# Block 2 compression: 32 offsets dealt to four groups of 32 array columns, folded by one product

**Profile.** The page is one execution under the profiler, slowest core; times in us unless marked ns, Lnnn a source line. Parts: engine busy times, 40 slices in busy tenths (PEclk is TensorE's granted clock), DMA queues, the critical chain, the costliest instruction groups (busy, mean ns, idle before and its releaser), DMA issues. The chain is left out here.

```text
span 3622.0 us, 53852 instructions
## 1 busy us (share of the span) xinstructions
PE 3415.3 (94%) x21888; PEld 2655.3 (73%) x21888; DVE 1914.6 (53%) x3275; ACT 1416.8 (39%) x2319; POOL 56.0 (2%) x44
## 2 busy tenths in 40 slices
PE   8898899999999998899999999999989999899898
PEld 6676578788876775687888878756677788566686
DVE  6643444577557444434676372257555542467454
ACT  6322433344344223323444233455543332555532
POOL 0010000000000110000000000000000000000000
PEclk9999999999999999899999999999999999899999
DMA  4222242222332213232223253112143342132242
GB/s 150 74 72 78 94 145 100 88 96 89 115 125 85 63 46 147 102 107 85 96 99 107 80 174 104 73 56 79 56 142 124 123 143 76 41 97 65 107 142 75
DMA packets 105381, 354.89 MB, mean 98 GB/s; under 512 B 12416, under 2 KB 12800, under 8 KB 102336
## 3 DMA queue, kind: packets, MB, share of 16 engines
q1 hardware_dynamic: 105152, 351.70, 28.4%
HBM read 306.96 MB, written 38.80 MB: 95 GB/s over the span
## 5 line engine op out<-in xcount | busy, mean ns | idle before, releaser
L225 PE MATMUL banks<-h_high,weights_high 128*128 128x512 f32 x2464 | 1004.1, 407 | 42.7 <-DVE weights_low L218 16.9
L226 PE MATMUL banks<-h_low,weights_high 128*128 128x512 f32 x2464 | 978.0, 397 | 0.0
L227 PE MATMUL banks<-h_high,weights_low 128*128 128x512 f32 x2464 | 976.4, 396 | 0.0
L225 PEld LDWEIGHTS banks<-h_high,weights_high 128*128 128x128 f32 x2464 | 471.4, 191 | 162.5 <-DVE weights_low L218 23.6
L227 PEld LDWEIGHTS banks<-h_high,weights_low 128*128 128x128 f32 x2464 | 471.6, 191 | 104.6
L226 PEld LDWEIGHTS banks<-h_low,weights_high 128*128 128x128 f32 x2464 | 472.6, 192 | 98.2 <-issue 3.3
L1595 ACT CAST weights_high<-ring 128x1024 fp32r<-128x1024 f32 (+1 forms) x128 | 144.5, 1132 | 498.1 <-PE banks L227 470.2
L218 DVE TENSOR_TENSOR weights_low<-ring,weights_high 128x1024 fp32r<-128x1024 f32 x140 | 172.7, 1233 | 304.5 <-ACT weights_high L213 303.0
L1641 DVE TENSOR_TENSOR weights_low<-ring,weights_high 128x1024 fp32r<-128x1024 f32 (+1 forms) x128 | 169.1, 1324 | 309.4 <-ACT weights_high L1595 309.4
L213 ACT CAST weights_high<-ring 128x1024 fp32r<-128x1024 f32 x140 | 146.5, 1046 | 425.6 <-PE banks L227 418.6
L1768 ACT CAST weights_high<-ring 128x1024 fp32r<-128x1024 f32 (+1 forms) x116 | 132.6, 1143 | 337.3 <-PE banks L227 337.3
(11 more groups left out here) (445 smaller groups left out, 5116.2 us busy)
## 6 DMA issues: line engine op xcount, KB each, us to landing
ring<-in_in SPq DMA_DIRECT2D x136, 512.0 KB, 3.8
ring<-in_up SPq DMA_DIRECT2D x88, 512.0 KB, 3.2
x<-in_gates SPq DMA_DIRECT2D x64, 512.0 KB, 3.9
ring<-in_gates SPq DMA_DIRECT2D x64, 512.0 KB, 3.5
ring<-in_down SPq DMA_DIRECT2D x32, 704.0 KB, 4.1
ring<-in_out SPq DMA_DIRECT2D x32, 512.0 KB, 3.2
ring<-in_branch SPq DMA_DIRECT2D x16, 768.0 KB, 4.4
stored<-g_spill SPq DMA_DIRECT2D x16, 768.0 KB, 4.5
```

Of the source, the lines that this page charges most:

```text
L225: pe.matmul(bank, core.wh[:, half, w], high, start=start, stop=False)
L226: pe.matmul(bank, core.wh[:, half, w], low, start=False, stop=False)
L227: return pe.matmul(bank, core.wl[:, half, w], high, start=False, stop=stop)
```

**Old kernel.**

- median of 3 runs: 3617.95 us (3616.01 to 3624.97)
- the profiled execution's own time: 3623.81 us
- its span in the profile: 3622.0 us
- mean granted clock of TensorE: 0.965
- granted clock, 2297 to 2325 us: 1.00
- TensorE matmul busy: 3415.3 us (94%)
- VectorE busy: 1914.6 us (53%)
- ScalarE busy: 1416.8 us (39%)
- compression products (L2323), records: 256

**Computes.**

```python
CMP_LEN, CMP_STRIDE, CMP_HIDDEN = 32, 16, 128
n_cmp = (S - CMP_LEN) // CMP_STRIDE + 1
tok = (jnp.arange(n_cmp) * CMP_STRIDE)[:, None] + jnp.arange(CMP_LEN)[None, :]

def compress(x_tok, pe, w1, w2):          # x_tok: (B, S, 64), w1: (32*64, 128), w2: (128, 64)
    blocks = (x_tok[:, tok] + pe).reshape(B, n_cmp, CMP_LEN * x_tok.shape[-1])
    return jax.nn.silu(blocks @ w1) @ w2

kc = compress(kc_tok, pe_k, wc1_k, wc2_k)
vc = compress(vc_tok, pe_v, wc1_v, wc2_v)
```

**Modification.** The products of offset `j` go to output partitions, and so array columns, `32*(j % 4)` onwards; every group accumulates eight offsets. The placed windows are padded from 31 to 32 columns an offset, with zeros. ScalarE copies the four partial sums (128x128) instead of applying SiLU. VectorE builds `folds`, the 128x32 sum of the four 128x32 column blocks of the identity, and a product with it adds the four parts and turns the result, where two transposes stood. SiLU is then applied by ScalarE as it moves that result from PSUM to SBUF, where VectorE copied it.

```diff
+    folds, halves = tmp[:, 2, 2 * P:2 * P + 32], tmp[:, 2, 2 * P + 64:3 * P]
...
             def compressed(j):
                 for half in range(2):
-                    lo = 64 * half
-                    mm = pe.matmul(banks[(7, 4)[half]][0:N_CMP, 0:P], placed[lo:lo + 64, j * N_CMP:(j + 1) * N_CMP],
-                                   w1[lo:lo + 64, j * P:(j + 1) * P], start=(j == 0), stop=(j == CMP_LEN - 1))
+                    lo, row = 64 * half, 32 * (j % 4)
+                    mm = pe.matmul(banks[(7, 4)[half]][row:row + 32, 0:P], placed[lo:lo + 64, j * 32:(j + 1) * 32],
+                                   w1[lo:lo + 64, j * P:(j + 1) * P], start=(j < 4), stop=(j >= CMP_LEN - 4))
...
-                        pe.wait_ge(sems["hid_silu"], half + 1)
-                        pe.transpose(banks[5 + half][:, 0:N_CMP], hidden_t[0:N_CMP, half, :], core.eye[0:N_CMP, 0:N_CMP])\
+                        pe.wait_ge(sems["hid_parts"], half + 1)
+                        pe.matmul(banks[5 + half][:, 0:32], hidden_t[:, half, :], folds, start=True, stop=True)\
                             .then_inc(sems["hid_turned"], 1)
...
-                if n == 32:
-                    for half in range(2):
-                        act.wait_ge(sems["hid_mm"], half + 1)
-                        act.activation(hidden_t[0:N_CMP, half, :], banks[(7, 4)[half]][0:N_CMP, 0:P], ACT.Silu)\
-                            .then_inc(sems["hid_silu"], 1)
...
+            def hidden_units(n):
+                for half in range(2):
+                    if n == 32:
+                        act.wait_ge(sems["hid_mm"], half + 1)
+                        act.copy(hidden_t[:, half, :], banks[(7, 4)[half]][:, 0:P]).then_inc(sems["hid_parts"], 1)
+                    if n == 33:
+                        act.wait_ge(sems["hid_turned"], half + 1)
+                        act.activation(hidden[:, half, 0:N_CMP], banks[5 + half][:, 0:N_CMP], ACT.Silu).then_inc(sems["hid_out"], 1)
...
             for n in range(count):
-                if n != 32:
-                    act.wait_ge(sems["projected"], n + 1)
-                else:
-                    beside(n)
-                    act.wait_ge(sems["projected"], n + 1)
+                hidden_units(n)
+                act.wait_ge(sems["projected"], n + 1)
...
-                if n != 32:
-                    beside(n)
+                beside(n)
...
-                    own(dve.tensor_tensor(placed[:, 0:CMP_LEN * N_CMP].rearrange("p (j n) -> p j n", j=CMP_LEN), windows,
-                                          pos.to_broadcast([P, CMP_LEN, N_CMP]), ALU.add))
+                    by_place = placed.rearrange("p (j n) -> p j n", j=CMP_LEN)
+                    own(dve.tensor_tensor(by_place[:, :, 0:N_CMP], windows, pos.to_broadcast([P, CMP_LEN, N_CMP]), ALU.add))
+                    own(dve.memset(by_place[:, :, N_CMP:32], 0.0))
+                    own(dve.tensor_tensor(halves, core.eye[:, 0:64], core.eye[:, 64:P], ALU.add))
+                    own.settle()
+                    own(dve.tensor_tensor(folds, halves[:, 0:32], halves[:, 32:64], ALU.add))
                     own.tell(sems["placed"])
                 if n == count - 1:
-                    for half in range(2):
-                        dve.wait_ge(sems["hid_turned"], half + 1)
-                        dve.tensor_copy(hidden[:, half, 0:N_CMP], banks[5 + half][:, 0:N_CMP]).then_inc(sems["hid_out"], 1)
                     own.settle()
```

More of the change, by code:

```diff
@@ L2235, in project2 @@
                "fv_out", "sv_mm", "sv_out", "vs_mm", "vs_out", "mem_squared", "mem_sum", "mem_rooted", "mem_inverted", "mem_spread",
-               "mem_normed", "mk_mm", "mk_out", "mv_mm", "mv_out", "placed", "hid_mm", "hid_silu", "hid_turned", "hid_out", "cmp_mm",
+               "mem_normed", "mk_mm", "mk_out", "mv_mm", "mv_out", "placed", "hid_mm", "hid_parts", "hid_turned", "hid_out", "cmp_mm",
                "f_biased", "f_exped", "own", "own_act", landed=landed) as (block, sems):
```

**Forecast.** The prediction took TensorE to bound the compression stretch: 10.2 us saved in four blocks, less 0.5 us for the full products replacing the transposes, gives 9.7 us, so 3608.3 us, between 3605 and 3613.

**Effect.** Run time stayed within half a per cent, down by 0.24%.

| | before | after |
|---|---|---|
| median of 12 runs each | 3623.5 us | 3614.44 us |
| lowest to highest | 3616.01 to 3630.32 us | 3603.41 to 3622.06 us |
| ratio, 95% interval | | 0.9976 [0.9965, 0.9988] |
| profiled execution, span | 3622.0 us | 3613.2 us |
| mean granted clock | 0.965 | 0.964 |

The changed kernel is 0.24% faster: 0.0024 x 3623.5 = 8.7 us, by the interval 4.3 to 12.7 us. (The twelve runs of the kernel before include the three of the first table, whose median was 3617.95 us.)

A forecast was written before the change was run, and what follows sets the result against it.

The forecast's parts named there:

- TensorE bounds this stretch, so the block is added to the end: Compression blocks stand between projection products, so their time, 14.5 us for four blocks, counts in full.
- Two streams give 57 ns, four 27, so eight should give 13.5; a block takes 1.06 us: Compression blocks: time per record falls as more streams overlap; each block drops from 3.62 us, 10.2 us saved in all.
- The rival, that no more than four streams overlap: Main rival for the size: 27 ns a compression record stay, 7 us are saved (3611 us); no separate chance given.
- The full products of the fold cost 0.25 us more a layer: In each layer, two full products, 128 rows deep, replace two transposes (0.24 us); 0.5 us added in all.
- VectorE's and ScalarE's new work is off the path: Both engines mostly wait in the compression stretch, so their added work was given no cost.
- Four strips on the same rows exclude one another: Compression blocks: row-half overlap breaks too, 107 ns a record, 6.9 us a block, kernel some 3631 us; slower had chance 0.05.
- 3608.3 us, between 3605 and 3613: Whole kernel's forecast time and range; gain just under 0.3%, chances 0.33 faster by more, 0.62 within 0.3%, 0.05 slower.

**Why the forecast was right about the block and missed the time.**

**The main cause: the eight tiles that the change lets run at the same time.** A tile is one half of the array's rows crossed with one strip of 32 columns; the kernel before kept two of them busy. Each block of 64 product records between two projection products fell from 3.62 to 1.08 us, four times, 10.1 us in all. Nothing else in the change is seen to move the time: with padding, fold and moved SiLU kept, but the strips used one after another, the kernel took 0.9997 times the time before (0.9987 to 1.0006), though effects of a microsecond or two would not show in that interval. The blocks follow one rule. A record occupies its tile for about 107 ns, as long as its weight load takes in the trace, and the records are spread over the tiles in use; some 0.2 us come on top for entry and exit. A block with 256 records on the same eight tiles took 3.70 us, 2.62 us more for 192 more records: 13.6 ns each, 109 ns for a tile.

| tiles in use | kernel | 64 x 107 ns / tiles | block, measured |
|---|---|---|---|
| 2 | before | 3.42 us | 3.62 us |
| 4 | two strips at a time | 1.71 us | 1.87 us |
| 4 | four strips on one row half | 1.71 us | 1.88 us |
| 8 | after the change | 0.86 us | 1.08 us |

The Trainium skill, "TensorEngine Tiling (Array Packing)", section "Available Configurations", lists 64x32 as a mode of eight independent tiles, and under "Key Properties" it says that different tiles can load weights and multiply in parallel. The traces agree, up to all eight.

**"TensorE bounds this stretch, so the block is added to the end": right.** With every offset computed four times (256 records a block) and the strips one after another the blocks grew by 30.7 us and the kernel by 31 us (25 to 37); with the same work and the four strips by turns, by 4.6 us and 5.8 us (2.2 to 9.4). In the pair of profiles one seventh of the gain looked given back (10.1 us less in the blocks, 8.8 us less in the span). One seventh of the 30.7 us would leave 26 us; the interval just reaches that, but nothing asks for it.

**"Two streams give 57 ns, four 27, so eight should give 13.5; a block takes 1.06 us": right, 1.08 us.** A stream is the records of one tile. (The 57 ns hold the entry and exit of the block, the 27 ns do not; without them two tiles give 53 ns.) The step from four to eight was carried over from products of block 1 on 64x64 tiles and was the open one. The rival, that no more than four streams overlap, would have left blocks of 1.9 us; it falls.

**"The full products of the fold cost 0.25 us more a layer": mis-sized.** The fold's two products of 128 rows stand where two transposes stood. From the start of the projection product ahead to the start of that behind it is 0.59 us instead of 0.57, where projection products follow each other by 0.23 us: breaking their row cost 0.34 us before and 0.36 us now, so 0.02 us more a layer and not 0.25. Without that term the forecast difference would have been 10.2 us, as in the blocks.

**"VectorE's and ScalarE's new work is off the path" (padding, folding matrix, copies and SiLU): right**, within the interval of the run with the strips one after another, which kept them all.

**"Four strips on the same rows exclude one another" (the way to slower): wrong.** With one row half alone and all four strips in use the block takes 1.88 us, not 6.9. The Trainium skill, "TensorE: Matmul & The Clock Gate", section "The mechanism", says that a weight load overlaps with matmuls in flight only when the row group differs. The measurement differs: here the weight loads of 107 ns had the row half in common for a whole block, and a record came every 29 ns (1.88 us for 64) all the same; a different strip was enough.

**"3608.3 us, between 3605 and 3613": missed; this is the step that failed.** The forecast took 9.7 us off 3617.95 us, the median of three runs. Over the twelve runs compared with the changed kernel, the kernel before has a median of 3623.5 us, 5.6 us more; less 9.7 us that would be 3613.8 us, and 3614.44 us was measured. So 5.6 of the 6.1 us by which the time was missed are the starting value: that term was mis-sized, at 3617.95 and not 3623.5 us. It was partly bad luck, as the two shortest of the 32 timed runs on record for the kernel before were among those three; but the third took 3624.97 us, and the profiled execution, known as well, 3623.81 us. The range was drawn for what the change might do, while single runs of one kernel lie 14 us apart (3616 to 3630 us). As a difference the forecast stands: 9.7 us against 8.7 (4.3 to 12.7), just under 0.3% as it was put. Some of that agreement is luck, as the term for the fold took off 0.5 us that was not there.

**Where the last 1.4 us went, between 10.1 in the blocks and 8.7 measured:** this stays within the interval, and may be nothing but scatter. Against 19 other runs of the kernel before, with a median of 3624.1 us, the changed kernel is 9.7 us shorter. The pair of profiles shows a granted clock of 0.86 before and 0.83 after in 49 us of the attention in layer 1, with TensorE busy for 39.5 and 39.6 us; other stretches differ both ways. The runs of the changed kernel scatter with the same quantity: 3603.4 us at a mean clock of 0.967, 3622.1 us at 0.961. Over these 12 runs and 20 of the kernel before with a clock on record, the mean clock is 0.964 in both, and one straight line of time over clock for both, an estimate from clocks rounded to 0.001, puts the changed kernel 10.9 us (standard error 0.7) lower at the same clock: nothing of the 10.1 us need be missing. That the change itself lowers the clock is not shown.

**What to carry to other kernels.**

Where small products with few output rows stand in line on a busy TensorE, count the tiles of the array that are in use at the same time, and give neighbouring products different tiles, by rows or by columns; dealing independent terms of one sum to several strips and adding them with one more product cost almost nothing here. The order matters: the same strips used one after another gave back nearly all of the gain. And for a change of a few tenths of a per cent, forecast the difference, and widen the range of the time by what the runs of the kernel before scatter.

**What was not expected of the hardware.**

- A change of strip overlaps by itself: with the strips one after another, the records at work in 0.2 us went from 8 to 10 up to 16 at the change, and a block took 3.21 us instead of 3.62 with one change in it. The first two records on the new strip started at 2301.16 us, before the last six on the old one (2301.25 to 2301.48 us), which stand ahead of them in the program. With seven changes, 256 records took 11.3 us, where 57 ns each would be 14.6 us. How far this reaches with other products was not measured.
- With the work made four times as much on eight tiles, at 13.8 ns a record, TensorE stood idle in the middle of a block: with 256 records in a block it stopped for 0.96 to 1.1 us in three of four blocks, behind 157, 220 and 196 records, waiting for nothing that the profile shows; with the strips one after another (44 ns a record) the same 256 records had no gap. The blocks of 64 records of the changed kernel show none. A supply of instructions that falls behind would fit: the profile's instruction queue moved a packet of 16 KB at 2304.49, 3067.43 and 3078.14 us, 1.3 to 1.5 us ahead of each gap, and in the block without a gap at 2316.93 us, only 1.1 us ahead of the block's end. No run tried it, so the cause stays open.
